# Output projection weights cast by their transfers, head loads reordered and the last output tile in halves

**Profiler page.** How to read it: one execution, slowest core, us unless ns; L and a number is a source line. 1 busy time by engine, 2 the same in 40 slices (tenths; PEclk the granted TensorE clock), 3 DMA queues, 4 the chain that set the end, 5 groups by cost and what they waited for, 6 DMA issues and landing times.

```text
span 836.8 us, 15477 instructions; the slowest of 8 cores (826.2 to 836.8 us)
## 1 busy us (share of the span) xinstructions
PE 765.3 (91%) x4686; PEld 431.9 (52%) x4686; DVE 560.0 (67%) x971; ACT 513.2 (61%) x992; POOL 269.8 (32%) x308
## 2 busy tenths in 40 slices
PE   2878799999869886999999999999999999999995
PEld 1333344444435443666666444467767767644442
DVE  2589799999995876788888111178888888821111
ACT  3189699999987786677777211176766676721111
POOL 2209601204130333455554200034444544410000
PEclk9989999999989999999999999999999999999998
DMA  9693434748776886697785763334344344114333
GB/s 199 130 223 119 156 73 112 144 97 164 136 186 137 181 174 130 119 150 128 126 127 101 155 110 50 51 51 77 57 71 78 54 75 71 32 21 63 52 51 51
DMA packets 49986, 89.57 MB, mean 107 GB/s; under 512 B 29808, under 2 KB 30704, under 8 KB 48752
## 3 DMA queue, kind: packets, MB, share of 16 engines
q0 software_dynamic: 14784, 54.01, 40.5%
q1 hardware_dynamic: 35120, 34.57, 14.4%
HBM read 99.67 MB, written 20.62 MB: 144 GB/s over the span
## 4 chain that ended last, share of the span: by engine, by line
PE 71%; DMA 9%; issue 7%; DVE 6%; ACT 5%; POOL 1%; DVEq 0%; ACTq 0%; SPq 0%; POOLq 0%
PE ps L1049 37%; PE ps L1083 21%; PE ps L804 4%; PE ps L725 4%; DMA h<-sb_hn2T 3%; PE ps L1053 3%; DMA sb_xio<-x 2%; DMA sb_hn2T<-sb_arena 2%; DVE sb_arena L1614 1%; DMA sb_r<-w_in 1%; DMA sb_arena<-bc 1%; PE ps L736 1%; DVE sb_arena L1753 1%; DVE sb_arena L1680 1%; ACT sb_xio L1216 1%
## 5 line engine op out<-in xcount | busy, mean ns | idle before, releaser
L1049 PE MATMUL ps<-sb_hn2T,sb_xio 128*128 128x343 bf16 (+1 forms) x2304 | 349.6, 311 | 14.3 <-DVE sb_arena L2055 10.3
L2055 DVE SCALAR_TENSOR_TENSOR sb_arena<-ps,sb_cst,sb_arena 128x341 f32<-128x341 f32 (+2 forms) x576 | 303.4, 590 | 58.7 <-ACT sb_arena L1533 58.4
L1049 PEld LDWEIGHTS ps<-sb_hn2T,sb_xio 128*128 128x128 bf16 x2304 | 222.2, 98 | 127.0 <-issue 17.2
L1533 ACT ACTIVATE sb_arena<-ps,sb_cst 128x341 f32<-128x341 f32 (+2 forms) x288 | 186.7, 654 | 81.1 <-PE ps L1049 54.0
L576 POOL TENSOR_TENSOR sb_arena<-sb_arena 128x342 bf16<-128x342 f32 x144 | 132.2, 920 | 195.7 <-ACT sb_arena L1507 169.5
L1083 PE MATMUL ps<-sb_r,sb_arena 128*128 128x512 bf16 x816 | 176.4, 379 | 0.0
L1083 PEld LDWEIGHTS ps<-sb_r,sb_arena 128*128 128x128 bf16 x816 | 79.8, 98 | 95.9
L2081 DVE SCALAR_TENSOR_TENSOR sb_bc<-ps,sb_smf,sb_bc 128x1024 f32<-128x1024 f32 x17 | 21.8, 1284 | 155.1 <-ACT sb_smf L1560 155.1
L725 PE MATMUL ps<-sb_arena,sb_r 128*128 128x512 bf16 (+1 forms) x480 | 98.1, 362 | 7.7 <-ACT sb_arena L1160 4.8
L1555 ACT ACTIVATE sb_xio<-ps 128x1024 bf16<-128x1024 f32 x17 | 17.4, 1023 | 142.2 <-PE ps L1083 142.2
L725 PEld LDWEIGHTS ps<-sb_arena,sb_r 128*128 128x128 bf16 x480 | 44.5, 102 | 57.0 <-issue 16.7
(11 more groups left out here) (120 smaller groups left out, 606.6 us busy)
## 6 DMA issues: line engine op xcount, KB each, us to landing
sb_xio<-w_up POOLq DMA_DIRECT2D x48, 512.0 KB, 6.1
sb_xio<-x SPq DMA_DIRECT2D x17, 512.0 KB, 6.0
sb_xio<-x POOLq DMA_DIRECT2D x17, 512.0 KB, 5.7
y<-sb_xio SPq DMA_DIRECT2D x17, 512.0 KB, 4.2
y<-sb_bc POOLq DMA_DIRECT2D x17, 512.0 KB, 5.6
sb_r<-w_down POOLq DMA_DIRECT2D x12, 512.0 KB, 7.7
sb_r<-w_in POOLq DMA_DIRECT2D x4, 1024.0 KB, 14.2
sb_hn2T<-w_o SPq DMA_DIRECT2D x4, 1024.0 KB, 10.0
```

What stands on the lines that cost most here:

```text
L1049: m = pe.matmul(bk[:, 0:n + 2], lhsT=wup[j % 3][:, kt, hb * 128:(hb + 1) * 128], rhs=hn2T[:, kt, HOF - 2 + t0:HOF + t0 + n], start=(kt == ...
L1533: act.activation(out=acc[:, 0:nq], in_=B[BANK[u] + i][:, 0:nq], func=AF.Identity, scale=C("wcf", 1, cc * 3), bias=C("bcf", 1, cc)).then_in ...
L2055: dve.scalar_tensor_tensor(out=acc[:, 0:nq], in0=bk[:, tap:tap + nq], scalar=C("wcf", 1, cc * 3 + tap), in1=acc[:, 0:nq], op0=ALU.mult, op ...
```

**Timings so far.**

| what | value |
|---|---|
| time, median of 2 runs | 850.58 us (842.98 to 858.18) |
| profiled execution | 837.83 us, span 836.8 us, cores 826.2 to 836.8 us |
| TensorE busy | 765.3 us, 91% of the span |
| VectorE busy | 560.0 us, 67% |
| ScalarE busy | 513.2 us, 61% |
| GpSimd busy | 269.8 us, 32% |
| GpSimd scaling of w_o (L485), x8 | 30.2 us, mean 3783 ns |
| TensorE's wait for it (L804) | 2.6 us |
| products that write yT (L1777), x16 of 128x1024 | mean 1270 ns |
| the first block's v projection (L736) ends | 43.28 us |
| its u projection starts | 49.51 us |
| last matmul ends | 827.28 us |

**Task.**

```python
def rmsnorm(x, g):
    y = x * lax.rsqrt(jnp.mean(x * x, axis=-1, keepdims=True) + EPS) * g

def layer(x, h0, conv_prev, ffn_prev, reset_first, ...):
    hn = rmsnorm(x, g_pre1)
    z = hn @ w_in                      # 1024 -> 4 x 512
    gate_a, xa, u, v = z[..., :512], z[..., 512:1024], z[..., 1024:1536], z[..., 1536:]
    xa_c, new_conv = causal_dwconv(xa, conv_prev, w_conv_a, b_conv_a)      # width 4
    h, h_last = rg_lru(xa_c, h0, w_r, b_r, w_i, b_i, lam, reset_first)     # gates by 8 blocks of 64, scan in time
    ya = rmsnorm(h * jax.nn.gelu(gate_a), g_out_a)
    vn = layernorm(v, g_v, b_v)
    yb = rmsnorm(spatial_gate(u, vn, w_s, b_s), g_out_b)  # u * (masked w_s 128x128 @ vn + b_s)
    mix = jnp.concatenate([ya, yb], axis=-1) @ w_o
    x = x + rmsnorm(mix, g_post1)
    hn2 = rmsnorm(x, g_pre2)
    up = hn2 @ w_up                    # 1024 -> 6144
    upc, new_ffn = causal_dwconv(up, ffn_prev, w_conv_f, b_conv_f)         # width 3
    f = (jax.nn.gelu(upc[..., :3072]) * upc[..., 3072:]) @ w_down
    x = x + rmsnorm(f, g_post2)
    return x, h_last, new_conv, new_ffn, vn
```

**Patch.** The output weights are loaded by GpSimd's queue with a cast to bf16, straight into their place, in two transfers. Their gains move to the products of VectorE that write yT: one product of 1024 elements becomes two of 512, each with a gain as the scalar. The state weights are issued only once x tile three has landed, and the first two input weights after them; the third input weight is issued right behind these. The gain row, the constants and the identity come behind the first four x tiles. In the last tile of the down projection, the sum of squares, the product and the store are done in halves: the residual is read back from y ahead of time, the sum is made on VectorE and SyncE stores each half. The calls of all engines, and with them RING_SEQ and NORM_SEQ, are put in another order (shown in part).

```diff
@@ -192,12 +193,11 @@
 
     gp2 = bc[:, 0:D]
     t2 = [bc[:, 1024 + 1024 * i:2048 + 1024 * i] for i in range(2)]
+    res, fin = xio[:, NXI + 1, :], xio[:, NXI + 2, :]
     junk2 = xio[:, NXI, 0:512].bitcast(BF16)
 
     win_sb = r48[:, 0:8 * 2048].rearrange("p (g a b) -> p g a b", g=4, a=8)
     wo_sb = r48[:, 8 * 2048:8 * 2048 + 8 * 1024].rearrange("p (a b) -> p a b", a=8)
-    wof = [hn2T[:, :, :].rearrange("p a b -> p (a b)")[:, 4096 * i:4096 * i + 4096].bitcast(F32).rearrange("p (a b) -> p a b", a=2)
-           for i in range(2)]
...
 
-    def sp_wo(i):
-
-        if i >= 2:
-            sp.wait_ge(l_wg, 2 * (i - 1))
-        sp.dma_start(out=wof[i % 2], in_=wo_d[:, 2 * i:2 * i + 2, :]).then_inc(m_wo[i % 2], 16)
-
     def sp_ident():
...
     def sp_a():
         sp_load(0)
-        sp_gpre()
         sp_load(1)
-        sp_cst()
-        sp_ident()
         sp_load(2)
         sp_load(3)
+        sp_ident()
+        sp_gpre()
+        sp_cst()
         sp_load(4)
         sp_load(5)
         sp_load(6)
         sp_load(7)
-        sp_wo(0)
-        sp_wo(1)
-        sp_wo(2)
-        sp_wo(3)
         sp_load(8)
+        sp_gains()
         sp_load(9)
         sp_load(10)
-        sp_gains()
         sp_load(11)
         sp_load(12)
         sp_load(13)
         sp_load(14)
+        sp_load(15)
+        sp_load(16)
         sp_store(0)
...
+        sp.wait_ge(m_xs[0], 16 * 6)
+        sp.wait_ge(m_xs[1], 16 * 6)
+        sp.wait_ge(m_xs[2], 16 * 5)
+        sp.dma_start(out=res, in_=y_d[ROW[16], :, :]).then_inc(m_yr, 16)
...
+        for h in range(2):
+            sp.wait_ge(v_zo, h + 1)
+            sp.dma_start(out=y_d[ROW[16], :, 512 * h:512 * h + 512], in_=fin[:, 512 * h:512 * h + 512]).then_inc(m_yo, 16)
...
     def pool_ws():
+        pool.wait_ge(m_x[3], 16)
         pool.dma_start(out=wsP[:, :, :], in_=wsp_d[:, :, :]).then_inc(m_ws, 16)
...
-    def pool_wg(i):
-
-        pool.wait_ge(m_cst, 16)
-        pool.wait_ge(m_wo[i % 2], 16 * (i // 2 + 1))
-        for z in range(2):
-            kt = 2 * i + z
-            gain = C("goa", 1, kt) if kt < 4 else C("gob", 1, kt - 4)
-            pool.tensor_scalar(out=wo_sb[:, kt, :], in0=wof[i % 2][:, z, :], scalar1=gain, scalar2=None, op0=ALU.mult).then_inc(l_wg, 1)
+    def pool_wo(k2):
+        pool.dma_start(out=wo_sb[:, 4 * k2:4 * k2 + 4, :], in_=wo_d[:, 4 * k2:4 * k2 + 4, :]).then_inc(m_wo[k2], 16)
...
         pool_ws()
         pool_win(1)
         pool_win(0)
+        pool_win(2)
         pool_wri()
         pool_tp(0, 0)
         pool_tp(0, 1)
         pool_tp(0, 2)
-        pool_win(2)
         pool_tp(0, 3)
         pool_win(3)
-        pool_wg(0)
-        pool_wg(1)
-        pool_wg(2)
-        pool_wg(3)
         pool_tp(1, 0)
         pool_tp(1, 1)
+        pool_wo(1)
+        pool_wo(0)
         pool_tp(1, 2)
         pool_tp(1, 3)
+        pool_tp(2, 0)
+        pool_tp(2, 1)
         pool_acc(0, 0)
         pool_acc(0, 1)
-        pool_tp(2, 0)
-        pool_tp(2, 1)
         pool_tp(2, 2)
+        pool_tp(2, 3)
...
         t = tiles_of(k)[s]
         pe.wait_ge(v_ys, 8 * (k + 1))
         if t == 0:
-            pe.wait_ge(l_wg, 8)
+            pe.wait_ge(m_wo[0], 16)
+            pe.wait_ge(m_wo[1], 16)
         if t > 0:
             pe.wait_ge(v_mn, t)
...
     def pe_a():
+        pe_norm(1, 0)
+        pe_norm(1, 1)
         pe_c1()
         pe_c2()
-        pe_norm(1, 0)
-        pe_norm(1, 1)
         pe_norm(1, 2)
         pe_norm(1, 3)
         pe_xa(0, 0)
@@ -838,151 +833,150 @@
         pe_v(0, 1)
         pe_v(0, 2)
         pe_v(0, 3)
+        pe_u(0, 0)
+        pe_s(0, 0)
         pe_ri(0, 0)
         pe_ri(0, 1)
-        pe_u(0, 0)
-        pe_s(0, 0)
         pe_s(0, 1)
...
+                if nh == 0 and ci == 16:
+                    m.then_inc(p_dh, 1)
...
+    def act_last():
+
+        act.wait_ge(p_dh, 1)
+        act.wait_ge(a_sf, 16)
+        act.activation(out=junk2[:, 0:512], in_=B[6][:, :], func=AF.Square, accum_out=smz[:, 0:1]).then_inc(a_z0, 1)
+        act.wait_ge(p_dn, 17)
+        act.activation(out=junk2[:, 512:1024], in_=B[7][:, :], func=AF.Square, accum_out=smz[:, 1:2]).then_inc(a_z1, 1)
+        act.wait_ge(a_z1, 1)
+        act.wait_ge(v_zb, 1)
+        act.activation(out=smz[:, 3:4], in_=smz[:, 1:2], func=AF.Ln, scale=1.0 / D, bias=smz[:, 2:3]).then_inc(a_zl, 1)
+        act.wait_ge(a_zl, 1)
+        act.activation(out=smz[:, 3:4], in_=smz[:, 3:4], func=AF.Exp, scale=-0.5).then_inc(a_zr, 1)
...
             dve.wait_ge(p_wo, tiles_of(k - 1)[-1] + 1)
         else:
             dve.wait_ge(p_cs, 4)
-        src = (ya, yb)[g]
+        src, gain = ((ya, "goa"), (yb, "gob"))[g]
         dve.wait_ge(a_rg, 2 * k + 2 - g)
-        dve.tensor_tensor(out=yT[:, 4 * g + 2 * h:4 * g + 2 * h + 2, 0:N], in0=src[:, 2 * h:2 * h + 2, 0:N],
-                          in1=rg[:, g, 0:N].unsqueeze(1).to_broadcast([128, 2, N]), op=ALU.mult).then_inc(v_ys, 2)
+        for j in (2 * h, 2 * h + 1):
+            dve.scalar_tensor_tensor(out=yT[:, 4 * g + j, 0:N], in0=src[:, j, 0:N], scalar=C(gain, 1, j),
+                                     in1=rg[:, g, 0:N], op0=ALU.mult, op1=ALU.mult).then_inc(v_ys, 1)
 
     def dve_mn(k, s):
         t = tiles_of(k)[s]
...
+    def dve_last():
+
+        dve.wait_ge(a_z0, 1)
+        dve.tensor_scalar(out=smz[:, 2:3], in0=smz[:, 0:1], scalar1=1.0 / D, scalar2=EPS, op0=ALU.mult, op1=ALU.add).then_inc(v_zb, 1)
+        for h in range(2):
+            if h == 0:
+                dve.wait_ge(p_dh, 1)
+            else:
+                dve.wait_ge(p_dn, 17)
+                dve.wait_ge(a_z1, 1)
+            dve.tensor_tensor(out=fin[:, 512 * h:512 * h + 512], in0=B[6 + h][:, :], in1=gp2[:, 512 * h:512 * h + 512],
+                              op=ALU.mult).then_inc(v_zt, 1)
+        dve.wait_ge(a_zr, 1)
+        dve.wait_ge(m_yr, 16)
+        for h in range(2):
+            dve.wait_ge(v_zt, h + 1)
+            dve.scalar_tensor_tensor(out=fin[:, 512 * h:512 * h + 512], in0=fin[:, 512 * h:512 * h + 512], scalar=smz[:, 3:4],
+                                     in1=res[:, 512 * h:512 * h + 512], op0=ALU.mult, op1=ALU.add).then_inc(v_zo, 1)
...
```

More of the change, by code:

```diff
@@ L254, in _build @@
         "v_halo", "p_up", "a_st", "a_t0", "v_ft", "v_fs", "a_ge", "l_g", "l_gs")]
+    p_dh, a_z0, v_zb, v_zt, a_z1, a_zl, a_zr, v_zo, m_yr, m_yo = [S(n) for n in (
+        "p_dh", "a_z0", "v_zb", "v_zt", "a_z1", "a_zl", "a_zr", "v_zo", "m_yr", "m_yo")]
     p_dn, a_sf, a_lf, a_rf, v_t2 = [S(n) for n in ("p_dn", "a_sf", "a_lf", "a_rf", "v_t2")]
@@ L592, in pool_c @@
             ci = CI[t]
+            if ci == 16:
+                continue
             pool.wait_ge(v_t2, ci + 1)
@@ L840, in pe_a @@
         pe_v(0, 3)
+        pe_u(0, 0)
+        pe_s(0, 0)
         pe_ri(0, 0)
         pe_ri(0, 1)
-        pe_u(0, 0)
-        pe_s(0, 0)
         pe_s(0, 1)
-        pe_norm(1, 4)
         pe_u(0, 1)
         pe_s(0, 2)
+        pe_u(0, 2)
+        pe_u(0, 3)
+        pe_norm(1, 4)
         pe_s(0, 3)
-        pe_u(0, 2)
         pe_g(0, 0)
+        pe_norm(1, 5)
         pe_g(0, 1)
-        pe_u(0, 3)
+        pe_g(0, 2)
+        pe_norm(1, 6)
+        pe_g(0, 3)
+        pe_norm(1, 7)
+        pe_xa(1, 0)
+        pe_xa(1, 1)
         pe_ri(0, 2)
@@ L888, in pe_a @@
         pe_g(1, 3)
+        pe_wo(0, 0)
         pe_ri(1, 2)
+        pe_s(1, 2)
+        pe_s(1, 3)
         pe_ri(1, 3)
-        pe_ss(1, 1)
-        pe_norm(1, 10)
+        pe_u(1, 2)
+        pe_norm(1, 11)
+        pe_u(1, 3)
+        pe_xa(2, 0)
+        pe_xa(2, 1)
         pe_v(2, 0)
-        pe_norm(1, 11)
         pe_v(2, 1)
+        pe_wo(0, 1)
         pe_v(2, 2)
         pe_v(2, 3)
+        pe_norm(1, 12)
+        pe_xa(2, 2)
+        pe_xa(2, 3)
         pe_wo(0, 2)
-        pe_xa(2, 0)
-        pe_xa(2, 1)
         pe_s(2, 0)
         pe_s(2, 1)
+        pe_ss(1, 1)
+        pe_ri(2, 0)
+        pe_ri(2, 1)
+        pe_norm(1, 13)
         pe_wo(0, 3)
-        pe_xa(2, 2)
-        pe_xa(2, 3)
+        pe_u(2, 0)
         pe_ss(1, 0)
-        pe_u(2, 0)
-        pe_ri(2, 0)
-        pe_norm(1, 12)
+        pe_u(2, 1)
         pe_s(2, 2)
-        pe_u(2, 1)
-        pe_ri(2, 1)
-        pe_wo(1, 0)
+        pe_norm(1, 14)
         pe_s(2, 3)
@@ L933, in pe_a @@
         pe_v(3, 3)
-        pe_wo(1, 3)
-        pe_ss(2, 0)
+        pe_wo(1, 1)
+        pe_xa(3, 0)
         pe_xa(3, 1)
         pe_xa(3, 2)
+        pe_wo(1, 2)
+        pe_s(3, 0)
         pe_xa(3, 3)
-        pe_s(3, 0)
+        pe_ri(3, 0)
+        pe_ri(3, 1)
+        pe_norm(1, 16)
+        pe_wo(1, 3)
         pe_s(3, 1)
+        pe_s(3, 2)
+        pe_u(3, 0)
+        pe_s(3, 3)
+        pe_ss(2, 0)
+        pe_u(3, 1)
+        pe_u(3, 2)
+        pe_u(3, 3)
         pe_wo(2, 0)
@@ L1263, in act_a @@
         act_vn(0, 3)
+        act_sq1(1, 0)
+        act_r1(1, 0)
         act_ri(0, 0)
         act_ri(0, 1)
+        act_sq1(1, 1)
         act_ex(0, 0)
         act_ex(0, 1)
```

(301 more changed lines are left out.)

378 lines of the change are left out of this document (139 added, 239 removed), and 38 rows, old and new, of tables (NORM_SEQ, RING_SEQ).

**Predicted.** Stage A, some 400 us, was taken as TensorE idle at its head, then running against VectorE; the part behind as bound by TensorE. From 843 us, -8 + 3 - 2.5, about -7.5, gave 836 us, range 824 to 850.

**After the run.** The edit cost 1.4% of the run time.

The changed kernel is slower: 853.38 us median of 11 runs (847.09 to 868.6), the kernel before beside it 850.74 us of 10 runs. The ratio after to before is 1.0138, 95% interval 1.0083 to 1.0193. The medians of the kernel before vary with single disturbed executions, which the ratio leaves out, so the ratio is the figure to use. The median of the kernel after divided by the ratio gives a level of 842 us for the kernel before, and on that level the ratio means 11.6 us more. The profiled execution's span went from 836.8 to 848.1 us.

The account below looks back on a forecast made before the run.

Parts of the forecast that it names:

- the head: Start of stage A: third input weight issued earlier, u projection and x tiles sooner, GpSimd scaling gone; 8 us less.
- 3 us more from VectorE: Gating products in stage A: sixteen become 32 halves with the gain, 1.5 to 4.6 us more, 3 us counted.
- the tail: Behind the last matmul: halves stored from SyncE overlap the first half with matmuls, saving 2 to 3 us, 2.5 counted.
- the new order of calls: Between the stages, where TensorE waits for VectorE: could add or take several us; not in the sum.
- the scaling's wait: TensorE's 2.6 us wait before the first output projection, to go with 30.2 us of GpSimd scaling; within the 8 us.
- strongest way to a slower time: Stage A: late first input weight and full VectorE, more work, worse order, hold TensorE in every block; 858 us.

Follow-up runs that it names:

- the edit: The changed kernel without TensorE's wait, before unit 18 of the up projection, for the transpositions of all 17 tiles; ratio to the kernel before 1.0141 (1.0039 to 1.0243).

**Why the prediction was wrong.**

The prediction was 836 us (824 to 850) and a small gain: 8 us less from the head, 3 us more from VectorE, 2.5 us less from the tail, the new order of calls "several" either way. Measured was a loss of 1.4%, ratio 1.0138 (1.0083 to 1.0193), with a median of 853.38 us.

**The main cause is the new order of the calls, taken together with that of the head loads.** A kernel with all other parts of the change (weights cast by their transfers, gains on VectorE, last tile in halves), but with the old order and the old head loads, and the weights issued once x tile 7 had landed, ran at 0.9979 (0.9944 to 1.0014) of the kernel before. The changed kernel ran at 1.0138. The difference, 0.0159, is 13.4 us on 842 us, and by both intervals some 8 to 19 us. Two steps failed. The prediction said that the order could add or take several us and counted it as nothing, and it took 8 us off for the head; order and head loads together, -8 in its sum, measured +13.4. The head loads were not tried alone; by 80 us TensorE has idled 0.7 us less with them and the new order than without, so what is lost is lost behind the head.

**Where the order costs it.** Mean of eight cores, TensorE idles 69.3 us of the first 440 us in the changed kernel and 60.3 us in the one with the old order, 9.0 us more. The added idle time lies in three places, and 2 us come back in the others: 3.5 us between 80 and 120 us, where a projection waits 4.0 us for a norm of v by ScalarE on every core; 2.4 us between 240 and 280, where one waits 4.7 to 5.4 us for VectorE on every core; and 5.2 us between 320 and 360 us, the hand-over from stage A to stage B, where TensorE waits 5.3 us for VectorE in place of 2.1 and 2.1 us for transpositions in place of 0.3. The granted clock falls with it: 0.91 against 0.99 of full speed between 80 and 120 us, and 0.94 against 0.98 between 320 and 360. The clock has two levels, 1.2 and 2.4 GHz, so such a mean is a mixture of both, and in these stretches the kernel with more idle time has more of the lower one. Summed over the first 440 us as one minus the granted clock times the length, that is 18.9 us against 13.8, an estimate of at most 5 us more, as part of it falls in idle time. The matmuls say as much: 82 fewer in the first 440 us, an estimate of 12 us at the 550 in 80 us that both do from 360 us on, 9.0 of them idle and some 3 slower work; the spans differ by 12.5 us, mean of eight cores. The Trainium skill, TensorE: Matmul & The Clock Gate, section on the HAM clock gate, says that the gate sets the clock by how busy TensorE has been; the trace agrees in that the added gaps and the lower clock stand together.

**By what path is only partly settled.** The trace of the changed kernel pointed to a chain: from 281 to 347 us little but transpositions into one staging buffer and stores from it, and TensorE waiting 6.0 us at its end. But the kernel before has such a chain too, from 300 to 334 us, and 6.0 us is the slowest core; the mean of the eight is 2.1 us. Three runs say that it is no single gate. Without TensorE's wait for it the ratio was 1.0141 and the idle time of the first 440 us 69.6 us, against 69.3 with it. With the second norms of the last three tiles moved behind it as well, 1.0112 (1.0032 to 1.0193), not told apart from the changed kernel, and ScalarE waited 8.5 us on the mean for a store of y. With these stores moved ahead too, 1.0149: idle time between 320 and 360 us fell from 7.5 to 3.2 us, and 5.2 us of it came back between 360 and 440 us, so the sum stayed, 69.2 against 69.3 us. The chain is where the late work shows, and the runs do not bear it out as what makes it late. Which of the moved calls does so was not tried one by one. What the traces show is that all cores start the output tiles later: the first by some 17 us, the fourth by 8, the ninth by 16 (210 to 214 us against 194 to 198), the last by 15 (305 to 316 against 294 to 300). All that hangs on a tile comes behind it: its norm, the transposition, the store.

**The head was sized from single waits.** The prediction took 8 us because the third input weight and the x tiles would come sooner and the scaling's wait would go. The u projection did start at 43.74 us in place of 49.51. But by 80 us TensorE had idled 26.8 us in place of 28.0, mean of eight cores, a gain of 1.1 us, and between 80 and 120 us 7.1 in place of 4.5, a loss of 2.6. The 2.6 us wait for GpSimd's scaling is gone too; it stood on two cores of eight, and TensorE now waits 4.0 us at 84 us for a norm of v by ScalarE on all of them. Between 60 and 80 us TensorE is busy 17.97 of 20 us, ScalarE 18.85 and VectorE 18.95. That a wait taken away ahead of such a full stretch is not time taken away is the reading of these rows; no run tried it alone.

**The products of VectorE.** Their size was forecast as 1.5 to 4.6 us more, of which 3 would be paid. By busy time the 32 products took 21.8 us where the 16 before took 19.6, and the eight short ones of the last block, which the forecast left out, 4.1 us where four took 1.4: together 25.9 in place of 21.0, 4.9 us more. What of it reaches the kernel's time is open between nothing and some 6 us: the kernel with the old order and all of this was at 0.9979, the one with the halves of the last tile alone at 0.9964, a difference of 1.3 us with an uncertainty of 4.7, and with the old products in the new order the ratio was 1.0182 (1.0086 to 1.0279), no better than with the new ones. The Trainium skill, VectorE: DVE Perf Modes, section on the TRN2 errata, says that operations with sources in SBUF pay a fixed extra latency per instruction, which a halved product pays twice; the trace agrees in direction, with 1.36 us busy for two products of 512 and 1.23 for one of 1024.

**The tail was forecast rightly, if a little small.** The halves of the last tile were to save 2 to 3 us. From the last matmul to the end of the span were 9.5 us and are 5.4, 4.1 us less. The halves alone gave 0.9964 (0.9921 to 1.0007), some 3 us.

The ratios split the result, on 842 us, into about -3 for the tail, +1.3 for weights and products and +13.4 for the order with the head loads. That these give back the measured 11.6 us is by construction, as each is a difference of two ratios. The prediction's strongest way to a slower time was a late first input weight and a full VectorE that, with more work and a worse order, holds TensorE in every block. It had the worse order right. That weight was issued 3.4 us later (15.13 us in place of 11.73 on the slowest cores), close to the 3 us forecast, but the first projection started only 1.1 us later, mean of eight cores, and waited for VectorE's normed tile both before and after. TensorE does wait longer for VectorE, between 240 and 280 us and in the hand-over, but not in every block; that VectorE's added work is the reason is not borne out.

**What to carry to other kernels.**

A change of the order of calls, where each of five engines works through a fixed list, can be the largest term, here 13.4 us, and is not to be counted as nothing before it is sized: compare when each engine reaches the same piece of work (here the ninth output tile) and what hangs on it, before adding up single waits. Testing an order with another way of loading needs that load put to the place where that order has room: in the old order the same casting transfers cost 1.3% when they stood in front of the x tiles, 1.3% when they came too late for their first use, and nothing that the runs tell apart in between. Where removing a wait changes nothing, look at what the next engine in the same chain waits for, and at the sum of idle time over the whole stage, not at the stretch that was mended. And look at all cores: a wait of 25.9 us on the slowest core was 13.1 on the mean of eight, hardly more than the 12.6 without the edit.

**What the runs showed of the hardware that was not expected.**

A transposition from SBUF to SBUF of one tile, 128x1024 in bf16, took 2.8 us from issue to landing at best (kernel before, 6.9 at worst) and 15.6 us at worst (changed kernel, 3.1 at best), the latter between 280 and 320 us, where the DMA engines' share was 0.97; the median was 4.5 us in the changed kernel and 3.7 before. GpSimd's convolution products (sixteen of 512 elements, four of 128) took 1535 ns on average in the changed kernel and 1321 before, the same code. Most of the growth is in the four short ones, 1729 ns in place of 1060, and with the old order and the rest of the change they took 840, the long ones 1367, so it goes with the order. The Trainium skill, GPSIMD Engine Reference, section Specifications, lists GpSimd's SBUF interfaces as shared with VectorE; no run here singled that out as the cause.
